# An unused tile of 416 bytes in front of the overlaid tiles

### Which function is being tuned?

```python
def reference(x, ...):
    for i in range(DEPTH):                      # DEPTH = 2
        h = rmsnorm(x, g[0])
        if i % N_MIXERS == 0:
            m = retention_mixer(h, ret_w_in[j], ret_w_out[j])
        else:
            m = diff_attention_mixer(h, diff_w_in[j], diff_w_out[j], ...)
        x = x + rmsnorm(m, g[1])
        h = rmsnorm(x, g[2])
        x = x + rmsnorm(swiglu(h, ffn_w_gate[i], ffn_w_up[i], ffn_w_down[i]), g[3])
    return x

def swiglu(h, w_gate, w_up, w_down):
    return (jax.nn.silu(h @ w_gate) * (h @ w_up)) @ w_down
```

### Which lines change?

One tile of 104 float32 values per partition is allocated behind the small tiles and used by nothing. Every tile allocated after it lies 416 bytes further on: `cs`, `g_post`, and all the tiles of the three overlaid sets. The tiles in front of it (`x`, `h`, `raw`, `w`, `g_pre`, `tmp`, `ident`, `junk` and the small ones) stay where they are. No instruction is added or taken away.

```diff
         stat = [sb(f"stat{j}", [P, 33]) for j in range(GROUP)]
 
+        sb("shift", [P, 104])
         with ExitStack() as one:
             cs = sb("cs", [P, 2, S], within=one)
         g_post = sb("g_post", [P, D])
```

### What did one profiled run look like?

The page is one execution under the profiler, slowest core; times in us unless marked ns, Lnnn a source line. Parts: engine busy times, 40 slices in busy tenths (PEclk is TensorE's granted clock), DMA queues, the critical chain, the costliest instruction groups (busy, mean ns, idle before and its releaser), DMA issues.

```text
span 1403.7 us, 16624 instructions
## 1 busy us (share of the span) xinstructions
PE 1382.1 (98%) x6828; PEld 1160.3 (83%) x6828; DVE 574.3 (41%) x585; ACT 452.9 (32%) x536; POOL 80.1 (6%) x129
## 2 busy tenths in 40 slices
PE   7999999999999999999999999999999999999997
PEld 5888888888889888888888889899798888888886
DVE  4625344353344223222333656668552222223342
ACT  4233324233333222212222455466341221223231
POOL 1000000000011000000000212222110000000000
PEclk9999999999999999999999999999999999999999
DMA  6231323332222322233223122314122223332221
GB/s 236 91 108 61 108 86 112 120 120 87 94 87 86 98 90 90 90 119 120 90 90 135 31 77 96 97 45 150 60 91 90 90 90 99 104 111 90 90 90 60
DMA packets 90264, 136.09 MB, mean 97 GB/s; under 512 B 2635, under 2 KB 68427, under 8 KB 90228
## 3 DMA queue, kind: packets, MB, share of 16 engines
q1 hardware_dynamic: 88512, 132.06, 28.9%
q10 hardware_dynamic: 1716, 3.51, 0.7%
HBM read 133.45 MB, written 4.21 MB: 98 GB/s over the span
## 4 chain that ended last, share of the span: by engine, by line
PE 94%; DVE 3%; POOL 1%; ACT 1%; DMA 0%; issue 0%; POOLq 0%; DVEq 0%; SPq 0%; ACTq 0%
PE ps L1139 30%; PE ps L1141 30%; PE ps L1140 30%; PE ps L1370 1%; PE ps L1185 1%; POOL rstd L446 1%; PE ps L1391 1%; PE ps L1392 1%; PE ps L1299 0%; PE ps L1380 0%; DVE tmp L826 0%; DMA g_pre<-in_norm_gains 0%; DVE tmp L842 0%; POOL spare_lo L470 0%; ACT junk L530 0%
## 5 line engine op out<-in xcount | busy, mean ns | idle before, releaser
L808 DVE TENSOR_TENSOR w_lo<-raw,w_hi 128x2048 fp32r<-128x2048 f32 (+1 forms) x105 | 238.2, 2269 | 459.7 <-ACT w_hi L521 457.1
L1139 PE MATMUL ps<-h_hi,w_hi 128*128 128x512 f32 (+1 forms) x992 | 373.4, 376 | 0.0
L1141 PE MATMUL ps<-h_hi,w_lo 128*128 128x512 f32 (+1 forms) x992 | 372.6, 376 | 0.0
L1140 PE MATMUL ps<-h_lo,w_hi 128*128 128x512 f32 (+1 forms) x992 | 372.5, 375 | 0.0
L521 ACT ACTIVATE w_hi<-raw 128x2048 fp32r<-128x2048 f32 x103 | 197.0, 1913 | 376.4 <-PE ps L1141 375.3
L1139 PEld LDWEIGHTS ps<-h_hi,w_hi 128*128 128x128 f32 x992 | 186.7, 188 | 34.0 <-DVE w_lo L808 0.2
L1140 PEld LDWEIGHTS ps<-h_lo,w_hi 128*128 128x128 f32 x992 | 186.8, 188 | 33.7
L1141 PEld LDWEIGHTS ps<-h_hi,w_lo 128*128 128x128 f32 x992 | 186.7, 188 | 33.7
L1139 PE MATMUL ps<-w_hi,act_hi 128*128 128x512 f32 x448 | 178.0, 397 | 0.1
L1141 PE MATMUL ps<-w_hi,act_lo 128*128 128x512 f32 x448 | 177.6, 396 | 0.0
L1140 PE MATMUL ps<-w_lo,act_hi 128*128 128x512 f32 x448 | 177.5, 396 | 0.0
(11 more groups left out here) (156 smaller groups left out, 1469.6 us busy)
## 6 DMA issues: line engine op xcount, KB each, us to landing
raw<-in_ret_w_in SPq DMA_DIRECT2D x23, 1024.0 KB, 5.2
raw<-in_ffn_w_gate SPq DMA_DIRECT2D x22, 1024.0 KB, 5.4
raw<-in_ffn_w_up SPq DMA_DIRECT2D x22, 1024.0 KB, 5.4
raw<-in_ffn_w_down SPq DMA_DIRECT2D x22, 1024.0 KB, 4.9
raw<-in_ret_w_out SPq DMA_DIRECT2D x8, 1024.0 KB, 4.9
raw<-in_diff_w_in SPq DMA_DIRECT2D x8, 1024.0 KB, 5.6
raw<-in_diff_w_in SPq DMA_DIRECT2D x8, 512.0 KB, 4.8
raw<-in_diff_w_out SPq DMA_DIRECT2D x4, 1024.0 KB, 4.9
```

Source lines behind the costliest of these rows:

```text
L808: nc.vector.tensor_tensor(out_ap, whole, high.bitcast(F32), ALU.subtract).then_inc(done, 1)
L1139: nc.tensor.matmul(out_ap, a_hi, b_hi, start=start, stop=False)
L1140: nc.tensor.matmul(out_ap, a_hi, b_lo, start=False, stop=False)
L1141: return nc.tensor.matmul(out_ap, a_lo, b_hi, start=False, stop=stop)
```

### How long did it take before?

| what | value |
|---|---|
| median of 3 runs | 1403.31 us (1403.1 to 1406.35) |
| span of the profiled execution | 1403.7 us |
| the profiled execution's granted TensorE clock | 0.997 |
| TensorE matmul (PE) busy | 1382.1 us, 98% |
| TensorE weight load (PEld) busy | 1160.3 us, 83% |
| VectorE (DVE) busy | 574.3 us, 41% |
| ScalarE (ACT) busy | 452.9 us, 32% |
| mean DMA rate | 97 GB/s |
| chain that ended last | PE 94%, DVE 3%, POOL 1%, ACT 1% |

### What happened to the run time?

The kernel now needs 0.69% less time.

The changed kernel takes 1395.6 us (median of 5 runs) against 1405.41 us (5 runs of the kernel before): ratio 0.9931, 95% interval 0.992 to 0.9942, so 9.8 us faster. The spans of the profiled executions differ by 1403.7 - 1393.8 = 9.9 us.

What follows compares the result with a forecast made beforehand. TensorE was taken to bound the kernel, busy 98% of the span; 1380 matmuls at 7.6 ns each give 10.5 us saved. Forecast 1393.3 us, range 1390.5 to 1398.0; faster by over 0.3% given 0.88.

Steps and rivals of the forecast that it cites:

- the unequal pair: Closing stages: weights at offset 0 against act at 96 take 234.4 ns per matmul; equal after the change, 227 ns.
- The place in the program: TensorE, busy 98% of the span, 94% of the chain: time saved there is saved at the end; VectorE, ScalarE can follow.
- The sum: Matmuls of w with act, and q and k tiles standing in for act: 1380 x 7.6 ns = 10.5 us.
- The matmuls in the attention's tail: About 60 of the 1440 matmuls, between waits for VectorE in the attention's tail, give nothing.
- What was left at zero: The 256-column matmuls of spare with h: no change counted.
- The rival in the prediction: Spare-act and retention's equal pairs: 312 matmuls go to 234 ns, w-act gains nothing; 2.4 us more, 1405.7 us; slower 0.02.
- The rule: All tiles after the small ones, 96 bytes past a multiple of 512, are brought to a multiple, like weights and h.

### Why was the prediction right?

**The cause.** In a closing stage (a projection out of a mixer, or an FFN's down projection) weights stream against stationary act tiles. The prediction read from the trace, with the offsets reckoned from the sizes in the code, that a 512-column matmul steps in 234.4 ns when weights at offset 0 stream against an act tile at offset 96, and in 226.7 to 226.8 ns when both operands begin at the same offset, and concluded that the unequal pair costs, not the act tile and not the stage. The runs bear it out. In the changed kernel the same pair, now equal, steps in 226.8 ns. With the act tiles alone moved to a multiple of 512 the kernel took 1395.29 us against 1405.61 us, and with the act tiles alone put back in the changed kernel 1405.34 us: the main cause of the 9.8 us is the offset between the act tiles and the weights that stream against them (1344 matmuls, 234.2 ns a step before and 226.8 ns after in the mean of all, 9.9 us), and the other overlaid tiles bring nothing that shows in the time. In the same two runs the spare weights, which begin at the same offset as act in the kernel before and in the changed one, stood at the other offset and were slow against act: a mean duration of 396 to 400 ns instead of 389 to 394.

**The place in the program.** It was forecast that time saved on TensorE is time saved at the end, since TensorE holds 94% of the chain. The stages bear it out: 2.48, 3.41 and 3.53 us in the stretches with the retention's out projection and the two FFNs, 0.32 us in the attention, nothing up to the third retention head. No other engine came to the front; the chain after has TensorE at 94% again.

**The sum.** Forecast were 1380 matmuls at 7.6 ns, 10.5 us; the spans differ by 9.9 us. The three stretches with the large closing stages hold 1260 such matmuls and gained 9.42 us, 7.5 ns each. The 7.6 ns came from 18 steps between starts that are printed to 10 ns; the mean of all steps gives 7.4 ns. The matmuls in the attention's tail were counted at about 0.6 us, and the attention with its out projection gave 0.32 us. The forecast itself, 1393.3 us, is 10.0 us below the 1403.31 us that the kernel before then had and not 10.5 us, which the prediction doesn't explain. The kernel before has a median of 1405.41 us with the later runs, so the gain, and not the time, is what to compare: 10.0 us forecast, 9.8 us measured.

**What was left at zero.** Matmuls of 256 columns with the spare weights stationary and h streaming went up, from 280 to 283 ns in the mean (two of the three groups; before first, then after):

```profile
L1141 PE MATMUL ps<-h_hi,spare_lo 128*128 128x256 f32 x64 | 17.9, 280 | 0.0
```

```profile
L1142 PE MATMUL ps<-h_hi,spare_lo 128*128 128x256 f32 x64 | 18.1, 283 | 0.0
```

Their steps went from 117.6 to 119.9 ns in the mean; 192 of them cost about 0.4 us. It was named and not priced.

**The rival in the prediction**, that an offset of 96 is what makes the equal pairs quick and that these would slow down at 0, is out: over all their steps the spare weights against act step in 226.9 ns at 0, and in 227.9 ns at 96. So an equal pair is not slower at 0 but about 1 ns quicker, and offset 96 has a small cost even where both operands have it. The prediction took the two as the same; 192 matmuls make this 0.2 us.

**The rule was too strict.** Prediction and change both asked for the same offset within 512 bytes. With all overlaid tiles 256 bytes past a multiple of 512 the kernel took 1393.67 us, 0.9921 of the time before, so a difference of 256 bytes is free; at 32, 64 and 128 bytes the step was 233, 233 and 232.5 ns. What fits all six offsets tried is a difference that is a multiple of 256 bytes. It also bears out the reckoned offsets, which no trace holds: unused tiles of 416 and 160 bytes, 256 apart, bring the whole gain, those of 32, 448 and 480 bytes do not. The page "SBUF — State Buffer" of the Trainium skill, section "Operand start alignment", asks only that an operand start at a multiple of its element size, and says of itself that it is about legality and timed nothing; every offset tried here is legal by it, and they differ by up to 7.7 ns a matmul. Why 256 bytes, and what in the memory or in TensorE waits, no run here shows.

### What carries over to other kernels?

Where float32r matmuls of 512 columns run back to back with a fresh stationary tile for each, look at the start addresses of the two operands: a few hundred unused bytes that bring them to the same offset within 256 bytes were worth 3% of each such matmul here. Read it from the distance between starts in a stream, pair by pair, since the busy share of TensorE was 98% with and without it. Compare pairs, not tiles: in the second FFN of the kernel before, the act tiles stepped in 227.8 ns with the spare weights and in 234.2 ns with the others.

### What was not expected of the hardware?

With 256 columns unequal offsets cost nothing here, and some of them gain. In the attention the spare weights stream against stationary h; equal offsets (the changed kernel, first) step in (825.91 - 822.79) / 26 = 120 ns, and 64 bytes apart (second) in (825.80 - 822.74) / 27 = 113.3 ns:

```profile
822.79 0.28 PE L1140 MATMUL ps<-spare_hi,h_hi 128*128 128x256 f32 x1
...
825.91 0.28 PE L1142 MATMUL ps<-spare_hi,h_lo 128*128 128x256 f32 x1
```

```profile
822.74 0.28 PE L1141 MATMUL ps<-spare_lo,h_hi 128*128 128x256 f32 x1
...
825.80 0.28 PE L1141 MATMUL ps<-spare_lo,h_hi 128*128 128x256 f32 x1
```

But 96 bytes apart, in the kernel before, they are no quicker than at equal offsets, 283 ns in the mean as in the changed kernel, where 64 bytes apart has 276 ns:

```profile
L1141 PE MATMUL ps<-spare_hi,h_lo 128*128 128x256 f32 x128 | 36.2, 283 | 0.0
```

Over all such steps the mean is 119.9 ns at 0, 96 and 256 bytes apart, 118.7 ns at 128, 116.8 ns at 32 and 113.3 ns at 64. So the kernel with the tiles at 64 bytes, slow in its closing stages, wins part of it back in the attention: that stretch takes 215.15 us, against 216.9 to 218.8 us in the seven other profiled executions. This is part of why its time, 1402.27 us, is 0.998 of the time before and not 1.000; its step of w with act, 233 ns instead of 234, is another. What was shown for 512 columns does not carry over to 256, and a rule for 256 columns wasn't looked for.
